# Prompt attention: weights applied to the branch products instead of the probabilities

**Profile.** One profiled execution on the slowest core, in us unless ns is written; L12 is line 12 of the kernel. 1 busy time (PEld: TensorE's weight loads), 2 busy tenths in 40 slices (PEclk: granted clock), 3 DMA queues, 4 the chain that ended last, 5 costly groups with the idle time before them and its releaser, 6 DMA issues.

```text
span 1260.1 us, 25031 instructions
## 1 busy us (share of the span) xinstructions
PE 1220.3 (97%) x9304; PEld 1090.7 (87%) x9304; DVE 800.9 (64%) x1460; ACT 572.1 (45%) x1015; POOL 192.7 (15%) x379
## 2 busy tenths in 40 slices
PE   5999999999999999999999998999999999999997
PEld 3899999999999998998556667999999999978775
DVE  2787778742323366242578866588988888733466
ACT  3365555532211135252466655146555666523443
POOL 3000000000000036642292061031000000041000
PEclk9999999999999999999989999989999999999999
DMA  9835555556332235768352064623333323394564
GB/s 295 278 105 183 163 176 170 172 174 207 127 119 77 85 100 123 168 167 250 85 126 60 2 202 119 214 93 98 101 101 92 97 87 92 108 290 128 160 188 127
DMA packets 222195, 179.88 MB, mean 143 GB/s; under 512 B 48136, under 2 KB 199480, under 8 KB 222025
## 3 DMA queue, kind: packets, MB, share of 16 engines
q1 hardware_dynamic: 215201, 160.28, 43.5%
q0 software_dynamic: 6896, 18.35, 4.9%
HBM read 169.47 MB, written 13.35 MB: 145 GB/s over the span
## 4 chain that ended last, share of the span: by engine, by line
PE 88%; DVE 5%; ACT 3%; DMA 2%; issue 1%; DVEq 1%; SPq 0%; POOL 0%; ACTq 0%; POOLq 0%
PE ps L1500 30%; PE ps L367 26%; PE ps L1101 9%; PE ps L326 3%; PE ps L2990 2%; PE ps L2165 2%; PE ps L1656 2%; PE ps L2182 1%; PE ps L2978 1%; DMA RAW<-in_w_ffn_out_dram 1%; PE ps L309 1%; PE ps L2155 1%; PE ps L2274 1%; PE ps L1708 1%; PE ps L447 1%
## 5 line engine op out<-in xcount | busy, mean ns | idle before, releaser
L1500 PE MATMUL ps<-UH,WH 128*128 128x288 f32 x512 | 152.2, 297 | 0.9 <-DVE RS L1588 0.9
L1500 PE MATMUL ps<-UH,WL 128*128 128x288 f32 x512 | 150.9, 295 | 0.0
L1500 PE MATMUL ps<-UL,WH 128*128 128x288 f32 x512 | 150.7, 294 | 0.0
L1500 PE MATMUL ps<-TB,WH 128*128 128x288 f32 x736 | 148.7, 294 | 0.0
L286 DVE TENSOR_TENSOR WL<-RAW,WH 128x1024 fp32r<-128x1024 f32 x61 | 75.7, 1243 | 113.5 <-ACT WH L282 111.4
L282 ACT ACTIVATE WH<-RAW 128x1024 fp32r<-128x1024 f32 x61 | 64.3, 1055 | 142.0 <-PE ps L367 128.7
L1500 PEld LDWEIGHTS ps<-TB,WH 128*128 128x128 f32 x736 | 118.1, 188 | 0.0
L1448 DVE TENSOR_TENSOR WL<-RAW,WH 128x512 fp32r<-128x512 f32 x144 | 98.9, 687 | 28.7 <-ACT WH L1443 28.7
L1500 PE MATMUL ps<-TB,WL 128*128 128x288 f32 x368 | 108.7, 295 | 0.0
L367 PE MATMUL ps<-UH,WH 128*128 128x288 f32 x480 | 103.7, 297 | 1.6 <-DVE WL L286 1.6
L1443 ACT ACTIVATE WH<-RAW 128x512 fp32r<-128x512 f32 x144 | 90.3, 627 | 28.7 <-PE ps L1500 23.5
(11 more groups left out here) (458 smaller groups left out, 2724.8 us busy)
## 6 DMA issues: line engine op xcount, KB each, us to landing
AW<-in_w_ada_dram SPq DMA_DIRECT2D x42, 512.0 KB, 4.5
RAW<-in_w_ffn_in_dram SPq DMA_DIRECT2D x72, 256.0 KB, 2.9
RAW<-in_w_ffn_out_dram SPq DMA_DIRECT2D x36, 512.0 KB, 3.9
RAW<-in_w_ffn_in_dram SPq DMA_DIRECT2D x34, 512.0 KB, 3.9
AR<-in_w_ffn_in_dram SPq DMA_DIRECT2D x18, 512.0 KB, 3.8
AR<-in_w_ada_dram SPq DMA_DIRECT2D x7, 1024.0 KB, 11.4
RAW<-in_w_ffn_out_dram SPq DMA_DIRECT2D x16, 448.0 KB, 3.7
AR<-in_w_ada_dram SPq DMA_DIRECT2D x14, 512.0 KB, 6.2
```

What stands on the lines that cost most here:

```text
L1500: mm = nc.tensor.matmul(acc(bank), W[g % 4][:, k * P:(k + 1) * P], R[:, k, :], start=(k == 0 and z == 0 and i in (0, 1, 3)), stop=(k == HK ...
```

**Old kernel.**

| what | value |
|---|---|
| median time | 1263.01 us |
| profiled execution, span | 1260.1 us |
| TensorE matmul / weight load busy | 1220.3 us / 1090.7 us |
| VectorE / ScalarE busy | 800.9 us / 572.1 us |
| one round of four steps, 695 to 714 us: PE, DVE, ACT busy | 17.44, 16.38, 11.99 us of 19.00 |
| granted TensorE clock in that round | 1.00 |
| weighting of the strips on VectorE (line 2546), all steps | 8.3 + 7.3 + 6.1 + 4.8 us |

**Computes.**

```python
s_s = einsum('bgrqd,bgqkd->bgrqk', qh, ks) * scale + bias_s
p_s = masked_softmax(s_s, (d_s >= 0)[:, :, None])
o_s = einsum('bgrqk,bgqkd->bgrqd', p_s, vs)
...
s_w = einsum('bgrqd,bkgd->bgrqk', qh, kw) * scale + tab[:, :, rel_bucket(d_w)]
p_w = masked_softmax(s_w, mask_w)
o_w = einsum('bgrqk,bkgd->bgrqd', p_w, vw)
o = g[0] * o_c + g[1] * o_s + g[2] * o_w
```

**Modification.** The exponentials are turned as they are, without weights. The products of the two branches go into two banks, 6 and 7, instead of one sum in bank 6. The weight of each query, the reciprocal sum times the gate, is spread over 64 rows by a matmul of a broadcast column with the identity. ScalarE copies the spread weights to SBUF. VectorE multiplies each branch's product by them and adds the products of the compressed branch and of the two others, one step later. The sample tokens' compressed branch now uses the upper half of bank 7, and its copies are split in two. The copy of bank 6 for every four steps is gone.

```diff
                 for g in range(NG):
-                    pe.wait_ge(pn_ready, 4 * u + 2 * br + g + 1)
+                    pe.wait_ge(p_ready, 4 * u + 2 * br + g + 1)
                     for k in range(t + 1):
                         mm = nc.tensor.transpose(ps[:, 4 + g, k * P:(k + 1) * P], X[xslot(u, 2 * br + g)][:, k * P:(k + 1) * P],
                                                  IDN[:, :])
...
             def values(u, br):
                 r, t = step(u)
                 pt_wait(pe, u, br)
-                out, c = ps[:, 6, t * P:(t + 1) * P], (MVS, MVW)[br] - MKC
-                if br == 0:
-                    if u % 4 == 0 and r >= 1:
-                        pe.wait_ge(o_a, r)
-                    for g in range(NG):
-                        nc.tensor.matmul(out[64 * g:64 * g + 64], VCP[32 * t:32 * t + 32, g * DH:(g + 1) * DH],
-                                         PTC[32 * t:32 * t + 32, REP * g + r, :], start=True, stop=False,
-                                         tile_position=(32 * t, 64 * g))
+                if u:
+                    pe.wait_ge(comb, 2 * (u - 1) + br + 1)
+                c = (MVS, MVW)[br] - MKC
                 for k in range(t + 1):
                     for g in range(NG):
-                        mm = nc.tensor.matmul(out[64 * g:64 * g + 64], NAT[:, k, c * P + g * DH:c * P + (g + 1) * DH],
-                                              PT[br][:, g, k * P:(k + 1) * P], start=False, stop=(br == 1 and k == t))
+                        mm = nc.tensor.matmul(ps[64 * g:64 * g + 64, 6 + br, 0:P], NAT[:, k, c * P + g * DH:c * P + (g + 1) * DH],
+                                              PT[br][:, g, k * P:(k + 1) * P], start=(k == 0), stop=(k == t))
                 mm.then_inc(av_done, 1)
+                if br:
+                    sample_cmp_pe(pe, u + 1)
+                else:
+                    pe.wait_ge(w_ready, u + 1)
+                k0 = xslot(u, 2 * br)
+                for g in range(NG):
+                    mm = nc.tensor.matmul(ps[64 * g:64 * g + 64, 6 + br, P:2 * P], WGT[:, k0 + g:k0 + g + 1].to_broadcast([P, DH]),
+                                          IDN[:, :], start=True, stop=True)
+                if br == 0:
+                    for g in range(NG):
+                        mm = nc.tensor.matmul(ps[64 * g:64 * g + 64, 6, 2 * P:3 * P], VCP[32 * t:32 * t + 32, g * DH:(g + 1) * DH],
+                                              PTC[32 * t:32 * t + 32, REP * g + r, :], start=True, stop=True,
+                                              tile_position=(32 * t, 64 * g))
+                mm.then_inc(o_ready, 1)
...
+            def weight_rows(u, br):
+                act.wait_ge(o_ready, 2 * u + br + 1)
+                nc.scalar.activation(WBS[br], ps[:, 6 + br, P:2 * P], ACT.Copy).then_inc(wb_read, 1)
+
...
             for u in range(NU + 1):
                 if u:
                     pt_evac(act, u - 1, 0)
-                if u % 4 == 1 and u > 1:
-                    o_evac(act, u // 4 - 1)
                 if 0 < u < NU:
                     exps(u, 0, 3)
                 if u:
                     pt_evac(act, u - 1, 1)
+                sample_cmp_act(act, u - 1)
+                if u > 1:
+                    weight_rows(u - 2, 1)
                 if 0 < u < NU:
                     exps(u, 3, 4)
+                if u:
+                    weight_rows(u - 1, 0)
                 if u == 2:
                     act.wait_ge(sb_in, 64)
                     nc.scalar.activation(SBI[:, :], AWF[:, 0:PAST + NI][:, ::-1], ACT.Copy).then_inc(rev_done, 1)
                 elif u == 3:
                     nc.scalar.activation(WBI[:, :], AWF[:, 1032:1032 + WIN + NI][:, ::-1], ACT.Copy).then_inc(rev_done, 1)
-                sample_cmp_act(act, u - 1)
-            o_evac(act, REP - 1)
+            weight_rows(NU - 1, 1)
...
-            def weighted(u, br):
+            def weights(u):
                 r, t = step(u)
-                k0 = xslot(u, 2 * br)
-                dve.wait_ge(p_ready, 4 * u + 2 * br + 2)
-                nc.vector.reciprocal(WGT[:, k0:k0 + 2], SUM[:, k0:k0 + 2])
+                k0 = xslot(u, 0)
+                w = WGT[:, k0:k0 + 4]
+                dve.wait_ge(p_ready, 4 * u + 4)
+                nc.vector.reciprocal(w, SUM[:, k0:k0 + 4])
                 nc.vector.drain()
-                for g in range(NG):
-                    x = X[k0 + g][:, 0:(t + 1) * P]
-                    nc.vector.tensor_scalar(x, x, WGT[:, k0 + g:k0 + g + 1], GN[:, 1 + br, r + REP * g, t:t + 1],
-                                            ALU.mult, ALU.mult).then_inc(pn_ready, 1)
+                w = w.rearrange("p (b g) -> p b g", b=2)
+                nc.vector.tensor_tensor(w, w, GN[:, 1:3, r:r + REP + 1:REP, t], ALU.mult).then_inc(w_ready, 1)
+
+            def combine(u, br):
+                r, t = step(u)
+                OB = OB2[2 * (u % 2):2 * (u % 2) + 2]
+                dve.wait_ge(wb_read, 2 * u + br + 1)
+                nc.vector.tensor_tensor(OB[br], ps[:, 6 + br, 0:P], WBS[br], ALU.mult)
+                nc.vector.drain()
+                if br == 0:
+                    nc.vector.tensor_tensor(OB[0], ps[:, 6, 2 * P:3 * P], OB[0], ALU.add).then_inc(comb, 1)
+                else:
+                    nc.vector.tensor_tensor(QT[:, 4 + r, t * P:(t + 1) * P], OB[0], OB[1], ALU.add).then_inc(comb, 1)
 
             for u in range(NU + 1):
-                for br in range(2):
-                    if u:
-                        weighted(u - 1, br)
-                    if u < NU:
-                        for g in range(NG):
-                            biased(u, 2 * br + g)
+                if u < NU:
+                    biased(u, 0)
+                    biased(u, 1)
+                if u:
+                    weights(u - 1)
+                if u > 1:
+                    combine(u - 2, 0)
+                if u < NU:
+                    biased(u, 2)
+                    biased(u, 3)
                 if u:
                     pt_evac(dve, u - 1, 1)
                 sample_cmp_dve(dve, u - 1)
+                if u > 1:
+                    combine(u - 2, 1)
+            combine(NU - 1, 0)
+            combine(NU - 1, 1)
...
-                pe.wait_ge(o_a, REP)
+                pe.wait_ge(comb, 2 * NU)
...
-
-        def o_evac(act, r):
-            act.wait_ge(av_done, 8 * (r + 1))
-            nc.scalar.activation(QT[:, 4 + r, 0:TP], ps[:, 6, :], ACT.Copy).then_inc(o_a, 1)
...
         def sample_cmp_pe(pe, u):
+            def turned(src, half):
+                for p in (2 * half, 2 * half + 1):
+                    c0 = 256 + (p % 2) * P
+                    nc.tensor.transpose(ps[0:CS, 7, c0:c0 + P], src[:, p, :], IDN[:, :])
...
+            elif u in CMP_COPY:
+                dst, half = ((SPC, 0), (SPC, 1), (SPCG, 0), (SPCG, 1))[CMP_COPY.index(u)]
+                act.wait_ge(o_ready, 2 * u)
+                nc.scalar.activation(dst[0:CS, 256 * half:256 * half + 256], ps[0:CS, 7, 256:512], ACT.Copy).then_inc(cmp_a, 1)
```

More of the change, by code:

```diff
@@ L157, in build @@
         STT = sb("STT", [TT, 9 * NT])
+        over_x = ExitStack()
+        FX = sb("FX", [P, HK * HT], F32, over_x)
+        over_x.close()
         FACX = sb("FACX", [P, HK * HT], F32R)
@@ L224, in build @@
         x_t = sem("x_t")
-        ada_ready = sem("ada_ready")
         bt_ready = sem("bt_ready")
@@ L1986, in attn_pool @@
             D_ = PX[:, 1240:1424].rearrange("p (b t) -> p b t", b=NB)
-            pool.wait_ge(exs_ready, 1)
+            pool.wait_ge(turned_a, EXS_READY)
             pool.drain()
@@ L2109, in attn_pe @@
             conv_pe(pe, 0, 0, 4)
-            pe.wait_ge(gn_ready, 1)
+            pe.wait_ge(turned_a, GN_READY)
             for b in range(NB):
@@ L2118, in attn_pe @@
                     mm.then_inc(spn_t, 1)
-            pe.wait_ge(exs_ready, 1)
+            pe.wait_ge(turned_a, EXS_READY)
             conv_pe(pe, 1, 0, 2)
@@ L2209, in attn_pe @@
                     scores(u + 1, 1)
-                sample_cmp_pe(pe, u - 1)
             values(NU - 1, 1)
@@ L2267, in sample_values @@
                 else:
-                    pe.wait_ge(cmp_a, 3)
+                    pe.wait_ge(cmp_a, 5)
                     pe.wait_ge(vnw_in, 32)
@@ L2360, in attn_act @@
             nc.scalar.activation(GN.rearrange("p c h t -> p (c h) t"),
-                                 ps[:, 0, 0:P].rearrange("p (t n) -> p n t", t=4)[:, 0:24, :], ACT.Copy).then_inc(gn_ready, 1)
+                                 ps[:, 0, 0:P].rearrange("p (t n) -> p n t", t=4)[:, 0:24, :], ACT.Copy).then_inc(turned_a, 1)
             compress_evac(act, 1, 0, 0, 3)
@@ L2364, in attn_act @@
             act.wait_ge(spn_t, 1)
-            nc.scalar.activation(EXS.rearrange("p g b t -> p (g b t)"), ps[:, 5, 0:480], ACT.Copy).then_inc(exs_ready, 1)
+            nc.scalar.activation(EXS.rearrange("p g b t -> p (g b t)"), ps[:, 5, 0:480], ACT.Copy).then_inc(turned_a, 1)
```

(47 more changed lines are left out.)

**Predicted.** TensorE, nearly saturated in the prompt attention, was taken as the limit. First spreads +4 us, second +1, stage end +1.2, less 3.3 of waits, gave about +3 us: 1266.0 us, range 1261.0 to 1271.0.

**Outcome.** Run time went up by 0.51%.

The kernel after takes 1269.45 us (median of four runs, 1268.66 to 1269.78) against 1263.08 us before: a ratio of 1.0051, 95% interval 1.0036 to 1.0065. A second set of runs gave 1269.30 against 1262.94 us, 1.0050 (1.0033 to 1.0066). The change costs about 6.4 us. The profiled execution spans 1267.0 us, that of before 1260.1 us.

What follows compares the result with a forecast made beforehand.

Steps and rivals of the forecast that it cites:

- That TensorE bounds the stage: Prompt attention: TensorE is nearly saturated, busy 17.44 of the 19 us of one head pair's round.
- lighter VectorE work would not pay: Prompt attention: VectorE, losing 26.5 us of weighting, ends a little lighter but does not set the pace.
- Spreads of the first branch: Prompt attention, where TensorE does not wait: their 3.5 to 4.5 us remain, entered as +4 us.
- Spreads of the second branch: Between the two turns, where TensorE waits for ScalarE's copy: most of 3.5 us vanishes, +1 us shows.
- Waits given back: TensorE's waits in prompt attention: 2.3 us for VectorE's weighting and perhaps 1 us beside return, 3.3 us.
- The end of the stage: Behind the last products, VectorE's weighting delays its copy of the next stage's first keys: about 1.2 us more.
- The sum: Whole change: +4, +1 and +1.2, less 3.3 of waits, about +3 us.
- The other side: Both turns run ahead, most of 9.9 us of waits go: near 1260 us; faster by over 0.2% had 0.18.
- The size of one spread: On TensorE: four more instructions in a group take 0.22 us, so 32 spreads 7.0 us, up to 9 us.

**Why the prediction held in its direction and its range, and gave half of the change.**

The main cause of the 6.4 us is the work that the change puts on TensorE: 32 spreads of the weights, four instructions each. With only these left out the kernel took 1263.1 us, as before (1262.8 us beside it), against 1269.4 us with them. With each done twice it took 1273.7 us. Where TensorE is full, a spread held up what follows by 0.22 us or more. Over the stage, with the time lost to the clock taken off, it was about 0.18 us for each spread, whether 16, 32 or 64 were done.

- **That TensorE bounds the stage, and that lighter VectorE work would not pay.** Right. VectorE was relieved of 26.5 us of weighting for 18.5 us of work behind the products, and the kernel became slower.
- **Spreads of the first branch (selected keys), forecast at 4 us, as TensorE does not wait where they stand.** The mechanism held in the rounds of steps where TensorE is full: left out, they gave back 0.87 us in the second round and as much in the third, 0.22 us for each spread, which is what the prediction took for four more instructions. The sum was too large, 2.65 us in the stage, as they gave back only 0.45 and 0.46 us in the first and last rounds. In the first, TensorE is idle for 2.5 of 20.70 us without any spreads.
- **Spreads of the second branch (window keys), forecast at 1 us, because they stand where TensorE waits for ScalarE's copy of the turned probabilities.** This is the step that failed. They cost 3.66 us. The cover was read from 7.6 us in 18 waits, but these are waits of TensorE's weight loads (PEld), which overlap matmuls still at work. The matmuls of the turns waited for that copy only 3.3 us in four waits before, one in each round, and 2.6 us in three with the change but without its spreads. These rows show the wait of the third round without spreads, then with them:

```profile
689.24 1.09 PE L2167 MATMUL ps<-IDN,AR 128*128 128x128 f32 x8 [0.75 <-ACT AR L2985]
...
692.14 1.09 PE L2167 MATMUL ps<-IDN,AR 128*128 128x128 f32 x8 [0.53 <-ACT AR L2978]
```

  Before the change it was 0.74 us in the same place. There the forecast came true: the spread took 0.22 us of the wait and delayed nothing. The other three spreads of the round have no such wait behind them. One cost 0.22 us and two, which follow matmuls of the sample tokens, 0.46 to 0.47 us.
- **Waits given back, forecast at 3.3 us.** Measured with all spreads left out: the first three rounds are 1.04, 0.31 and 1.25 us shorter than in a trace of before with that stretch at full clock, the last 0.27 us longer. That is 2.3 us.
- **The end of the stage, forecast at 1.2 us.** From the first to the third group of turned sample keys it took 6.05 us before and 6.97 us with all but the spreads changed: 0.9 us.
- **The sum.** Forecast were 4 + 1 + 1.2 - 3.3, about 3 us. Measured on the stage are 6.0 us for both branches' spreads (82.77 against 88.79 us), 0.9 us at the end and 2.3 us back, so 4.6 us. The stage of the sample tokens that follows added about 0.5 us (49.07 against 48.59 us, with the lost clock taken off), for which the sum had no term. That the time fell inside the range owes much to the 5 us that it left on either side, and to terms that were off in opposite directions.
- **The other side, 1260 us, if most waits went and the spreads filled what gaps remained.** Part of it happened: the turns' waits for VectorE's weighting went, and in the first round the spreads did fill gaps. But the matmuls' idle time in the second and third rounds was only 0.9 and 1.6 us before and 0.75 us without the spreads, too little for eight spreads of 0.22 us and more.

The size of one spread was right: four more matmul instructions in a group took 0.22 us before, and so did a spread right behind its products. The Trainium skill's page "TensorE: Matmul & The Clock Gate", section "Wait — 56ns, not 53.3ns?", gives 55.6 ns from one 128-column matmul to the next at full clock. By that, the trace agrees: 0.22 us for four instructions is 55 ns each. Why a spread behind the sample tokens' matmuls costs twice as much was not tested.

What stays open is the rest of the 6.4 us. With the time lost to the granted clock taken off, before and after differ by 4.7 us in the timed executions and by about 5 us in the traced stretch (137.7 against 132.8 us). The other 1.6 us go with a lower granted clock: a mean of 0.9874 in eight executions of after against 0.9886 in 48 of before. Whether the change brings that about was not settled; the run without spreads had 0.9877 and the one with each done twice 0.9885.

**What to carry to other kernels.**

When a step is taken off an engine with room and its replacement lands on the engine that is full, price the replacement at its whole duration. Idle time hides only new work that stands right in front of it. So look for the waits of the matmuls themselves, not of the weight loads that overlap them, and count how many of the new operations have one behind them: here it was one spread of the eight in a round. To learn what a small operation costs in a line of work, leave it out and double it: the way the stage answers to the number of them says whether the engine is full.

**What the runs showed of the hardware that was not expected.**

TensorE's granted clock fell to half, from 2.4 to 1.2 GHz, at about the same places in some executions of a kernel and not in others. In one execution of before it was at half from about 647 to 654 us, a loss of 3.41 us; in another of the same program that stretch ran at full clock, and 1.70 us were lost at 775 to 779 us instead. These are windows of 4 us in the first of them:

```profile
644.00:648.00 4.00, 2.06 (x15) 1.41 (x12) 3.19 (x11) 2.80 (x7) 3.56 (x6) 0.93 0.92 191
648.00:652.00 4.00, 4.00 (x29) 3.01 (x27) 2.08 (x3) 2.80 (x7) 3.56 (x9) 0.50 0.55 157
652.00:656.00 4.00, 4.00 (x31) 2.84 (x32) 2.74 (x11) 1.05 (x2) 3.71 (x5) 0.72 0.66 186
```

TensorE was busy for 2.06 of the 4 us in which the clock fell. In the same 4 us it was busy for 2.85 us in the execution that kept its clock. The time lost to the clock is not all paid: the first round of the prompt attention took 23.45 us in the first execution and 21.74 us in the second, so 1.71 us of the 3.41 us showed in its length; at full clock TensorE is idle for 2.8 us of that round. With the change it is busier there, and 22.66 against 21.11 us went with a loss of about 1.7 us. Two traces of one round may so differ by 1.7 us with no change in the program, as much as the change itself moves a round; the granted clock has to be read before the lengths.
